# A softmax denominator carried by ones beside V, in a decoder layer with parallel mixers

## The chip, the cores and the metric

One Trainium2 chip, 8 NeuronCores, one sequence of the batch of 8 on each core, with no exchange between cores. The metric is the device time in microseconds of the slowest core. The engines of a core are TensorE (PE; its weight loads are shown as PEld), VectorE (DVE), ScalarE (ACT), GpSimd (POOL) and the sync engine (SP), which issues most transfers. They run side by side, each its own instructions strictly in program order, and wait for each other on semaphores.

## What is computed

The layer normalises x, projects it to six parts, runs a recurrent mixer (RG-LRU) on two of them and a dilated attention on q, k, v and a gate, normalises and joins both, projects, and adds the result to x. The attention mixes three patterns, weighted by their softmax denominators:

```python
DILATED_PATTERNS = ((128, 1), (512, 4), (2048, 16))
...
    p = jnp.exp(scores - m)
    denom = jnp.sum(p, axis=-1, keepdims=True)
    out = jnp.einsum('bhrnqk,bhrnkd->bhrnqd', p, vc.astype(jnp.float32)) / denom
    lse = (m + jnp.log(denom))[..., 0]
...
        outs, lses = zip(*[dilated_attention(qh, kh, vh, w, d) for (w, d) in DILATED_PATTERNS])
        wts = jax.nn.softmax(jnp.stack(lses, axis=0), axis=0)
        att = jnp.einsum('pbhs,pbhsd->bhsd', wts, jnp.stack(outs, axis=0))
        yb = att.transpose(0, 2, 1, 3).reshape(B, S, D_ATT).astype(x.dtype) * jax.nn.silu(gb)
        yb = rms_norm(yb, norm_att[l])
```

Weighting each pattern's output by its share of the denominators is the same as adding up all numerators and all denominators over the three patterns and dividing once. The kernel does that: 8 heads of 64, 2,048 positions, one running numerator and one running denominator per query and head.

## The kernel before

The program is a list of operations written in Python order; each names what it reads and writes, and the waits are worked out from that (class Prog). A matmul that reads a P buffer signals, since the buffer's next writer waits for it. A fence makes every engine wait for everything before it.

The stages follow each other. Setup and the input norm (to 125 us of the profiled execution); the recurrent mixer (to 318); q and k (lines 611 to 647): 32 blocks of 128 rows by 512 columns, each 8 matmuls on PE, two rotary products on DVE (T1, T2), their sum QR on POOL (line 631), and two blocks later four transposes on PE and a copy on ACT. In the fourth block rec_tail ends the recurrent mixer: 16 matmuls, two ACT passes, four multiplies on DVE (line 586). Then V (lines 650 to 658): 16 blocks, 8 matmuls and one ACT copy into V1 each. V1 is stored to DRAM (vscr) and read back in two other row orders: V2 (rows with stride 4), whose load runs during the gate projection (lines 664 to 668), and V3 (stride 16), whose load stands behind the fence of line 670, because V3 lies where the weights were. Then the attention loop, and after another fence the output projection.

The attention loop runs over items (c, j, kind): c is one of four groups of 512 queries, j one of four pairs of heads, and kinds 0 and 1 are the pattern of 128 (own block and the one before), 2 and 3 that of 512 with stride 4, 4 that of 2,048 with stride 16. Kind 3 doesn't exist for c = 0, so there are 76 items. Step t does at_a of item t and at_c of item t - 2. at_a: the scores of both heads on PE (line 726), their exponential on ACT into P (line 730), and a mask multiplied in place on DVE (line 738). at_c: the PV matmuls. The numerators of both heads go to one PSUM bank bN, head a to partitions 64a to 64a + 63 (line 775); a matmul with a matrix of ones (ones64, line 780) puts the denominators into a second bank bD in the same places. The first PV of the loop waits for V3; all PVs name V1, V2 and V3 as read.

With kind 4 a pair ends: ACT takes the logarithm of the denominators and the exponential of its negative (lines 787, 788), DVE multiplies into TN (line 789), POOL multiplies by the gate into YB4[j] (line 791), squares it and adds the squares up (lines 794 to 797). TN and LD have two buffers, YB4 four, P four. Four items after the last pair of a c, at_d (lines 806 to 815) sums the squares over partitions on PE, takes the root on ACT, and scales the four YB4 into yT on DVE.

Of the kernel before, what the change touches and what calls it, by code (L numbers as in the profile page):

```python
# [150 lines left out]
def build_program():  # L151
# [10 lines left out]
    vscr_d = nc.dram_tensor("vscr", [S, 512], BF16, kind="Internal").ap()  # L162
# [3 lines left out]
    with contextlib.ExitStack() as st:  # L166
# [429 lines left out]
        o_V = alloc(NB * 512 // 2)  # L596
        o_V2 = alloc(NB * 512 // 2)
        o_sgb = alloc(4 * S // 2)
        o_rt = o_yT + 4096
        QT = b16v(o_QT, 4 * S).rearrange("p (j t) -> p j t", j=4)  # L600
        KT = b16v(o_KT, 4 * S).rearrange("p (j t) -> p j t", j=4)
        V1 = b16v(o_V, NB * 512).rearrange("p (b h m) -> p b h m", b=NB, h=8)
        V2 = b16v(o_V2, NB * 512).rearrange("p (b h m) -> p b h m", b=NB, h=8)
# [46 lines left out]
        for blk in range(NB):  # L650
            b = it[0] % 4
            it[0] += 1
            for kc in range(8):
# [17 lines left out]
        OP("sync", lambda e: e.dma_start(out=V3.rearrange("p b h m -> p (b h m)"), in_=vscr_d.rearrange("(i r) e -> i (r e)", r=16)),  # L671
           reads=["vscr"], writes=["V3"], dma_sem="vs2")
        cur[0] = o_hT
        o_P = alloc(4 * 512)
        o_LD = alloc(2 * 512)
        o_TN = alloc(2 * 512)
        o_YB = alloc(4 * 512)
        o_SQ = alloc(512)
        o_SQS = alloc(512)
        o_SQB = alloc(256)  # L680
        o_RB = alloc(512)
        assert cur[0] <= o_W
        Pt = [b16v(o_P + s * 512, 1024).rearrange("p (a n) -> p a n", a=2) for s in range(4)]
        LD = [f32v(o_LD + s * 512, 512) for s in range(2)]
        RD = LD
        TN = [f32v(o_TN + s * 512, 512) for s in range(2)]
        YB4 = [f32v(o_YB + s * 512, 512) for s in range(4)]
# [29 lines left out]
        def at_a(i):  # L717
            c, j, kind = items[i]
            sb_ = (i % 2) * 2
            pt = i % 4  # L720
# [20 lines left out]
        def at_c(i):  # L741
            c, j, kind = items[i]
            pt = i % 4
            pair = c * 4 + j
            par = pair % 2
            bN, bD = 4 + 2 * par, 5 + 2 * par
            Pn = 128
            mms = []
            for a in range(2):
                h = 2 * j + a  # L750
                r0, r1 = a * 64, (a + 1) * 64
                mm = []
                if kind in (0, 1):
                    us = [u for u in range(4) if 4 * c + u - kind >= 0]
                    for u in us:
                        kb = 4 * c + u - kind
                        mm.append((bank(bN, 128 * u, 128 * u + 128, r0, r1), V1[:, kb, h, :], Pt[pt][:, a, 128 * u:128 * u + 128]))
                    lo = 128 * us[0]
                    mm.append((bank(bD, lo, 512, r0, r1), None, Pt[pt][:, a, lo:512]))
                elif kind in (2, 3):  # L760
                    ck = c - (kind - 2)
                    for r in range(4):
                        mm.append((bank(bN, r, 512, r0, r1)[:, ::4], V2[:, 4 * ck + r, h, :], Pt[pt][:, a, 128 * r:128 * r + 128]))
                        mm.append((bank(bD, r, 512, r0, r1)[:, ::4], None, Pt[pt][:, a, 128 * r:128 * r + 128]))
                else:
                    for r in range(16):
                        mm.append((bank(bN, r, 512, r0, r1)[:, ::16], V3[0:Pn, r, h, :], Pt[pt][0:Pn, a, 32 * r:32 * r + 32]))
                        mm.append((bank(bD, r, 512, r0, r1)[:, ::16], None, Pt[pt][0:Pn, a, 32 * r:32 * r + 32]))
                mms.append(mm)
            first = [[kind == 0, kind == 0], [kind == 0, kind == 0]]  # L770
            for idx in range(len(mms[0])):
                for a in range(2):
                    (of, lh, rh) = mms[a][idx]
                    if lh is not None:
                        OP("tensor", (lambda e, of=of, lh=lh, rh=rh, st=first[a][0]: e.matmul(of, lhsT=lh, rhs=rh, start=st, stop=False,  # L775
                                                                                            skip_group_check=True)),
                           reads=[("P", pt), "V1", "V2", "V3"], writes=[("pb", bN)])
                        first[a][0] = False
                    else:
                        OP("tensor", (lambda e, of=of, rh=rh, st=first[a][1]: e.matmul(of, lhsT=ones64[0:Pn, :], rhs=rh, start=st, stop=False,  # L780
                                                                                      skip_group_check=True)),
                           reads=[("P", pt), "ones64"], writes=[("pb", bD)])
                        first[a][1] = False
# [136 lines left out]
```

How the kernel before makes its waits and increments, by code:

```python
                def body(eng):  # L102
                    waited = {}
                    for i in per_eng[ename]:
                        o = ops[i]
                        need = {}
                        for d in o["deps"]:
                            od = ops[d]
                            need[od["sem"]] = max(need.get(od["sem"], 0), od["val"])
                        for s, v in need.items():
                            if waited.get(s, 0) < v:
                                eng.wait_ge(sems[s], v)
                                waited[s] = v
                        if o["fn"] is None:
                            continue
                        ins = o["fn"](eng)
                        if o["sem"] is not None:
                            if o["dma_sem"] is not None:
                                lst = ins if isinstance(ins, (list, tuple)) else [ins]
                                assert len(lst) == o["ndma"]
                                for x in lst:
                                    x.then_inc(sems[o["sem"]], 16)
                            else:
                                ins.then_inc(sems[o["sem"]], 1)
```

## Time and profile before

| | us |
|---|---|
| median of 2 runs | 719.83 (719.58 to 720.08) |
| profiled execution | 722.9 |
| its span, first to last instruction, slowest core | 721.4 |
| spans of the 8 cores | 708.2 to 721.4 |
| busy: PE / DVE / ACT / POOL | 499.2 / 324.0 / 307.7 / 183.5 |
| mean granted TensorE clock, slowest core | 0.818 |

The profile is of the slowest core. Busy time counts instructions under way, and those of PE overlap each other, so a busy PE need not be at its peak. Beside it stand the chain of work that ended last, which tells who was waited for, and the granted clock of TensorE as a share of its full 2.4 GHz, 0.5 being 1.2 GHz.

### The profile page before, as it was taken

What the parts mean: (1) busy time and instruction counts of PE and PEld (TensorE: products, weight loads), DVE (VectorE), ACT (ScalarE), POOL (GpSimd) and SP (SyncE); (2) the same over time, 40 slices, a digit from 0 to 9 for tenths busy, and PEclk for the clock granted to TensorE, in tenths of its full rate; (3) what the DMA queues carried; (4) which work ended last, traced back from release to release, by engine and by line L of the source; (5) the groups of instructions that cost most, each with busy time, mean ns of one, the idle gap of its engine ahead of it and who ended that gap; (6) DMA issues with size and microseconds to landing.
All of it is one profiled execution on the core that took longest, in us unless ns stands there. A gap on an engine that the chain in (4) does not pass through costs nothing.

```text
span 721.4 us, 11363 instructions; the slowest of 8 cores (708.2 to 721.4 us)
## 1 busy us (share of the span) xinstructions
PE 499.2 (69%) x4264; PEld 261.0 (36%) x4264; DVE 324.0 (45%) x366; ACT 307.7 (43%) x410; POOL 183.5 (25%) x128
## 2 busy tenths in 40 slices
PE   1877654875380933336899299958798887947995
PEld 0111242332130411112455144436566665733442
DVE  4211245143858558646666100016765566533443
ACT  2323650328273664713223134346666566532332
POOL 1000000000222213321566200003443242342665
PEclk9999755878596875658899699979988788778999
DMA  8999436000000060000000613330000000003896
GB/s 205 297 295 308 132 97 105 1 0 0 1 0 0 8 110 0 1 0 0 1 1 1 87 31 107 127 118 3 3 2 3 3 2 3 2 2 116 267 322 229
DMA packets 18711, 53.88 MB, mean 75 GB/s; under 512 B 1377, under 2 KB 9697, under 8 KB 17505
## 3 DMA queue, kind: packets, MB, share of 16 engines
q1 hardware_dynamic: 11378, 44.77, 18.7%
q0 software_dynamic: 7280, 8.39, 8.2%
q8 instruction: 35, 0.57, 0.3%
q14 instruction: 18, 0.15, 0.1%
HBM read 51.06 MB, written 10.49 MB: 85 GB/s over the span
## 4 chain that ended last, share of the span: by engine, by line
PE 56%; DVE 17%; DMA 10%; ACT 8%; issue 6%; POOL 1%; SPq 0%; POOLq 0%; DVEq 0%; ACTq 0%
PE ps L839 8%; PE ps L618 8%; DMA big<-w_ada 7%; PE ps L775 6%; PE ps L439 6%; PE ps L726 5%; PE ps L780 5%; DVE big L482 4%; PE ps L654 4%; PE ps L430 4%; PE ps L488 3%; PE ps L340 3%; ACT big L730 2%; DVE big L530 2%; DVE big L738 2%
## 5 line engine op out<-in xcount | busy, mean ns | idle before, releaser
L738 DVE TENSOR_TENSOR big<-big 128x1024 bf16<-128x1024 bf16 x76 | 77.4, 1033 | 115.4 <-ACT big L730 114.8
L730 ACT ACTIVATE big<-ps 128x1024 bf16<-128x1024 f32 x76 | 75.4, 1018 | 44.2 <-PE ps L726 31.2
L488 PE MATMUL ps<-big 128*128 128x512 f32 x64 | 41.4, 808 | 75.4 <-DVE big L482 75.4
L775 PE MATMUL ps<-big 128*64 128x32 bf16 (+1 forms) x984 | 79.9, 264 | 12.7 <-DVE big L738 7.8
L780 PE MATMUL ps<-big 128*64 128x32 bf16 (+3 forms) x800 | 80.6, 286 | 0.0
L618 PE MATMUL ps<-big 128*128 128x512 bf16 x256 | 65.2, 402 | 20.5 <-POOL big L544 18.3
L791 POOL TENSOR_TENSOR big<-big 128x512 f32<-128x512 f32 x16 | 23.4, 1460 | 178.2 <-DVE big L789 90.2
L340 PE MATMUL ps<-big 128*1 128x512 f32 x96 | 48.9, 665 | 27.0 <-DMA big<-w_ada 27.0
L439 PE MATMUL ps<-big 128*128 128x512 bf16 x256 | 59.1, 392 | 8.8 <-POOL big L422 8.8
L775 PEld LDWEIGHTS ps<-big 128*64 128x64 bf16 x984 | 54.9, 137 | 25.1 <-issue 23.1
L726 PE MATMUL ps<-big 64*128 64x32 bf16 (+1 forms) x984 | 53.1, 257 | 14.5 <-ACT big L730 13.4
L839 PE MATMUL ps<-big 128*128 128x512 bf16 x256 | 58.6, 388 | 5.9 <-DVE big L813 4.4
L488 PEld LDWEIGHTS ps<-big 128*128 128x128 f32 x64 | 16.2, 264 | 97.5 <-issue 97.2
L631 POOL TENSOR_TENSOR big<-big 128x512 bf16<-128x512 f32 x32 | 40.7, 1273 | 42.1 <-PE ps L618 25.0
L780 PEld LDWEIGHTS ps<-big 128*64 128x64 bf16 x800 | 51.2, 143 | 0.0
L542 POOL TENSOR_TENSOR big<-big 128x1024 bf16<-128x1024 f32 x8 | 17.7, 2212 | 131.2 <-DVE big L530 131.2
L726 PEld LDWEIGHTS ps<-big 64*128 64x128 bf16 x984 | 36.4, 139 | 33.0 <-issue 32.3
L643 ACT ACTIVATE big<-ps 128x512 bf16<-128x512 bf16 x32 | 19.1, 597 | 66.7 <-PE ps L640 66.7
L854 POOL TENSOR_TENSOR big<-big 128x1024 f32<-128x1024 f32 x16 | 37.6, 2347 | 34.0 <-DVE big L851 18.0
L482 DVE SCALAR_TENSOR_TENSOR big<-big 128x1024 f32<-128x1024 f32 x24 | 41.4, 1724 | 2.5
L618 PEld LDWEIGHTS ps<-big 128*128 128x128 bf16 x256 | 24.9, 103 | 48.0 <-issue 27.4
L439 PEld LDWEIGHTS ps<-big 128*128 128x128 bf16 x256 | 25.6, 100 | 44.8 <-issue 17.8
(118 smaller groups left out, 686.0 us busy)
## 6 DMA issues: line engine op xcount, KB each, us to landing
big<-x SPq DMA_DIRECT2D x32, 512.0 KB, 6.1
big<-w_ada SPq DMA_DIRECT2D x8, 1536.0 KB, 18.1
out<-big SPq DMA_DIRECT2D x16, 512.0 KB, 4.0
big<-w_in POOLq DMA_DIRECT2D x6, 1024.0 KB, 14.0
big<-vscr SPq DMA_DIRECT2D x2, 2048.0 KB, 8.1
big<-w_out POOLq DMA_DIRECT2D x1, 2048.0 KB, 17.2
vscr<-big SPq DMA_DIRECT2D x1, 2048.0 KB, 10.3
big<-wbd SPq DMA_DIRECT2D x1, 512.0 KB, 6.5
```

What stands on the lines that cost most here:

```text
L340: OP("tensor", (lambda e, n=n: e.matmul(bank(n, 0, 512, 0, 1), lhsT=smc(SM_SC + kc), rhs=wada_sl[s][:, n * 512:(n + 1) * 512], start=(kc = ...
L439: OP("tensor", (lambda e, kc=kc, b=b, tc=tc: e.matmul(bank(b), lhsT=Wsl[s_][:, kc, cj * 128:(cj + 1) * 128], rhs=hT[:, kc, tc * 512:(tc + ...
L482: OP("vector", (lambda e, k=k: e.scalar_tensor_tensor(out=XC, in0=X[:, 1 + k + t0:1 + k + t0 + TH_], scalar=cw(k), in1=XC, op0=ALU.mult, o ...
L488: OP("tensor", (lambda e, g=g, q=q, b=b: e.matmul(bank(b), lhsT=wbd[:, g * 4 + cj, :], rhs=XC[:, q * 512:(q + 1) * 512], start=True, stop= ...
L618: OP("tensor", (lambda e, kc=kc: e.matmul(bank(b), lhsT=hT[:, kc, blk * 128:(blk + 1) * 128], rhs=Wsl[s][:, kc, :], start=(kc == 0), stop= ...
L631: OP("gpsimd", (lambda e: e.tensor_tensor(out=QR[r], in0=T1[r], in1=T2[r], op=ALU.add)), reads=[("T1", r), ("T2", r)], writes=[("QR", r)])
L726: OP("tensor", (lambda e, lh=lh, rh=rh, lo=lo, hi=hi, M=M, a=a: e.matmul(bank(sb_ + a, lo, hi, 0, M), lhsT=lh, rhs=rh, start=True, stop=Tr ...
L730: OP("scalar", (lambda e: e.activation(out=Pt[pt][0:Pn], in_=sview, func=AF.Exp, scale=0.125)), reads=[("pb", sb_), ("pb", sb_ + 1)], writ ...
L738: OP("vector", (lambda e: e.tensor_tensor(out=pv, in0=pv, in1=mview, op=ALU.mult)), reads=[("P", pt), "maskT"], writes=[("P", pt)])
L775: OP("tensor", (lambda e, of=of, lh=lh, rh=rh, st=first[a][0]: e.matmul(of, lhsT=lh, rhs=rh, start=st, stop=False, skip_group_check=True)) ...
L780: OP("tensor", (lambda e, of=of, rh=rh, st=first[a][1]: e.matmul(of, lhsT=ones64[0:Pn, :], rhs=rh, start=st, stop=False, skip_group_check= ...
L839: OP("tensor", (lambda e, h=h, ec=ec: e.matmul(bank(b0 + h), lhsT=yT[:, ec, blk * 128:(blk + 1) * 128], rhs=woutb[:, ec, h * 512:(h + 1) * ...
```

## The change

Each head's V tile grows from 64 to 128 columns: V1 and V2 hold V in one half and ones in the other (head 0: V first, head 1: ones first). One matmul of 128 output partitions then gives numerator and denominator of a head, in one bank per head; the separate matmuls with ones64 go away for kinds 0 to 3. Kind 4 keeps V3 with 64 columns and both matmuls. Head 0 now has its numerator in partitions 0 to 63 and its denominator in 64 to 127 of bank bA, head 1 the other way round in bank bB.

What comes with it: V1 is filled with ones by one memset on POOL, issued in the fourth block of the q and k stage. The V copy becomes two half copies into V1 and a third, packed one into a staging tile VP, from which 16 stores of 128 KB fill a second DRAM copy vscr2 for V3. vscr is 4 MB instead of 2. V2 has 4 MB, lies where hT lay, and is loaded behind the fence. P has three buffers instead of four, LD, TN and YB one each. The logarithm and TN are done in two halves of 64 partitions. Since YB has one buffer, a tensor_scalar on DVE (line 810) stores YB times the norm weight to yT at the end of every pair, and at_d multiplies yT in place.

```diff
+        V2 = b16v(o_hT, NB * 1024).rearrange("p (b h m) -> p b h m", b=NB, h=8)
...
             if i == 3:
                 rec_tail()
+                OP("gpsimd", lambda e: e.memset(V1.rearrange("p b h m -> p (b h m)"), 1.0), writes=[("V", b) for b in range(NB)],
+                   extra=[tail_last[0]])
...
+            OP("scalar", (lambda e, pv=pv, v1b=v1b: e.activation(out=v1b[:, :, 0, 0:64], in_=pv[:, :, 0, :], func=AF.Copy)),
                reads=[("pb", b)], writes=[("V", blk)])
+            OP("scalar", (lambda e, pv=pv, v1b=v1b: e.activation(out=v1b[:, :, 1, 64:128], in_=pv[:, :, 1, :], func=AF.Copy)),
+               reads=[("pb", b)], writes=[("V", blk)])
+            vs_ = blk % 2
+            OP("scalar", (lambda e, b=b, vs_=vs_: e.activation(out=VP[vs_], in_=bank(b), func=AF.Copy)),
+               reads=[("pb", b)], writes=[("VP", vs_)])
+            OP("sync", (lambda e, blk=blk, vs_=vs_: e.dma_start(out=vscr2_d[blk * 128:(blk + 1) * 128, :], in_=VP[vs_])),
+               reads=[("VP", vs_)], writes=["vscr2"], dma_sem="vp%d" % vs_)
...
         p.fence(ALL_E)
+        OP("sync", lambda e: e.dma_start(out=V2.rearrange("p (n r) h m -> p n (r h m)", n=4),
+                                         in_=vscr_d.rearrange("(n i r) e -> i n (r e)", n=4, r=4)),
+           reads=["vscr"], writes=["V2"], dma_sem="vs1")
+        OP("sync", lambda e: e.dma_start(out=V3.rearrange("p b h m -> p (b h m)"), in_=vscr2_d.rearrange("(i r) e -> i (r e)", r=16)),
+           reads=["vscr2"], writes=["V3"], dma_sem="vs2")
...
                     for r in range(4):
-                        mm.append((bank(bN, r, 512, r0, r1)[:, ::4], V2[:, 4 * ck + r, h, :], Pt[pt][:, a, 128 * r:128 * r + 128]))
-                        mm.append((bank(bD, r, 512, r0, r1)[:, ::4], None, Pt[pt][:, a, 128 * r:128 * r + 128]))
+                        mm.append((bank(b_, r, 512)[:, ::4], V2[:, 4 * ck + r, h, :], Pt[pt][:, a, 128 * r:128 * r + 128]))
...
+            OP("scalar", lambda e: e.activation(out=LD[64:128, :], in_=bank(bA, 0, 512, 64, 128), func=AF.Ln),
+               reads=[("pb", bA)], writes=["LDa"])
+            OP("scalar", lambda e: e.activation(out=LD[0:64, :], in_=bank(bB, 0, 512, 0, 64), func=AF.Ln),
+               reads=[("pb", bB)], writes=["LDb"])
+            OP("scalar", lambda e: e.activation(out=LD, in_=LD, func=AF.Exp, scale=-1.0), reads=["LDa", "LDb"], writes=["RD", "LDa", "LDb"])
+            OP("vector", lambda e: e.tensor_tensor(out=TN[0:64, :], in0=bank(bA, 0, 512, 0, 64), in1=LD[64:128, :], op=ALU.mult),
+               reads=[("pb", bA), "RD"], writes=["TNa"])
+            OP("vector", lambda e: e.tensor_tensor(out=TN[64:128, :], in0=bank(bB, 0, 512, 64, 128), in1=LD[0:64, :], op=ALU.mult),
+               reads=[("pb", bB), "RD"], writes=["TNb"])
+            OP("gpsimd", (lambda e: e.tensor_tensor(out=YB, in0=TN, in1=sgb[:, j, c * 512:(c + 1) * 512], op=ALU.mult)),
+               reads=["TNa", "TNb", ("sgb", j)], writes=["YB"])
...
+            OP("vector", (lambda e: e.tensor_scalar(out=yT[:, 4 + j, c * 512:(c + 1) * 512], in0=YB, scalar1=ppc(PP_NATT + j), scalar2=None,
+                                                    op0=ALU.mult)),
+               reads=["YB", "pp"], writes=[("yT", 4 + j)])
```

What VectorE does in the loop, before; L738 is the mask, L789 TN:

```order
L738 TENSOR_TENSOR big<-big 128x1024
L789 TENSOR_TENSOR big<-ps,big 128x512
L738 TENSOR_TENSOR big<-big 128x1024 x5
L789 TENSOR_TENSOR big<-ps,big 128x512
L738 TENSOR_TENSOR big<-big 128x1024 x5
```

And with the change; L753 is the mask, L799 and L801 the halves of TN, L810 the new tensor_scalar, which reads what POOL makes of TN:

```order
L753 TENSOR_TENSOR big<-big 128x1024
L799 TENSOR_TENSOR big<-ps,big 64x512
L801 TENSOR_TENSOR big<-ps,big 64x512
L810 TENSOR_SCALAR big<-big 128x512
L753 TENSOR_TENSOR big<-big 128x1024 x5
L799 TENSOR_TENSOR big<-ps,big 64x512
L801 TENSOR_TENSOR big<-ps,big 64x512
```

Between one pair's masks and the next there are now three instructions instead of one, the last of which reads a product of POOL.

POOL around the q and k stage, with the change; L545 ends the recurrent mixer, L635 is the rotary sum QR (L631 before, 32 in a row), L616 the memset:

```order
L543 TENSOR_TENSOR big<-big 128x1024
L545 TENSOR_TENSOR big<-big 128x1024
L635 TENSOR_TENSOR big<-big 128x512 x3
L616 MEMSET big 128x16384
L635 TENSOR_TENSOR big<-big 128x512 x29
L262 DMA big<-w_in 128x8x512 x2
```

The memset stands ahead of the fourth of the 32 sums. SP's transfers between the input and the output stage, before (L659 store of V1, L661 load of V2, L671 load of V3):

```order
L347 DMA big<-x 128x1024 x9
L659 DMA vscr<-big 128x16x512
L661 DMA big<-vscr 128x4x2048
L671 DMA big<-vscr 128x8192
L831 DMA big<-x 128x1024 x3
```

And with the change (L670 stores of VP, L672 store of V1, L681 load of V2, L684 load of V3):

```order
L348 DMA big<-x 128x1024 x9
L670 DMA vscr2<-big 128x512 x16
L672 DMA vscr<-big 128x16x1024
L681 DMA big<-vscr 128x4x4096
L684 DMA big<-vscr2 128x8192
L846 DMA big<-x 128x1024 x3
```

The order of store and loads is the same; 16 stores come ahead, and the fence now stands between L672 and L681, where it stood between L661 and L671.

## Rows read from the trace of the kernel before

**Rows 1.** The page, chain of waits: share of the span by engine.
```profile
PE 56%; DVE 17%; DMA 10%; ACT 8%; issue 6%; POOL 1%; SPq 0%; POOLq 0%; DVEq 0%; ACTq 0%
```
**Rows 2.** Timeline of PE: start us, us, engine, line, operation, count, wait before it.
```profile
485.75 0.22 PE L775 MATMUL ps<-big 128*64 128x32 bf16 x2
...
574.60 0.22 PE L775 MATMUL ps<-big 128*64 128x32 bf16 x2
...
581.21 0.34 PE L775 MATMUL ps<-big 128*64 128x128 bf16 x2 [0.52 <-DVE big L738]
...
581.62 0.57 PE L780 MATMUL ps<-big 128*64 128x128 bf16 x2
581.83 0.57 PE L775 MATMUL ps<-big 128*64 128x128 bf16 x2
...
585.42 0.22 PE L775 MATMUL ps<-big 128*64 128x32 bf16 x2
...
587.43 0.41 PE L775 MATMUL ps<-big 128*64 128x128 bf16 x8
...
639.32 0.26 PE L775 MATMUL ps<-big 128*64 128x32 bf16 x2
```
**Rows 3.** Timeline of ACT in the same period.
```profile
577.07 0.60 ACT L787 ACTIVATE big<-ps 128x512 f32<-128x512 f32 x1 [1.19 <-PE ps L775]
577.76 0.63 ACT L788 ACTIVATE big<-big 128x512 f32<-128x512 f32 x1
```
**Rows 4.** Timeline of DVE in that period and the next.
```profile
578.49 0.69 DVE L789 TENSOR_TENSOR big<-ps,big 128x512 f32<-128x512 f32 x1 [1.81 <-PE ps L780]
579.40 4.77 DVE L738 TENSOR_TENSOR big<-big 128x1024 bf16<-128x1024 bf16 x3 [0.22 <-ACT big L730]
...
590.22 0.69 DVE L738 TENSOR_TENSOR big<-big 128x1024 bf16<-128x1024 bf16 x1
```
**Rows 5.** Windows: us; busy PE, PEld, DVE, ACT, POOL; TensorE clock; DMA share, GB/s.
```profile
581.20:584.60 3.40, 3.40 (x36) 2.82 (x38) 2.98 (x2) 1.45 (x2) 2.29 (x2) 0.52 0.00 0
```
**Rows 6.** Timeline of POOL in that period.
```profile
579.33 1.18 POOL L791 TENSOR_TENSOR big<-big 128x512 f32<-128x512 f32 x1 [8.11 <-DVE big L789]
580.65 1.31 POOL L796 TENSOR_TENSOR big<-big 128x512 f32<-128x512 f32 x1
```
**Rows 7.** Groups by line and shape: busy us, mean ns, idle before, releaser.
```profile
L806 DVE CAST big<-big 128x512 bf16<-128x512 f32 x4 | 1.7, 420 | 4.0 <-POOL big L797 4.0
```
**Rows 8.** Timeline of DVE, POOL and PE around the recurrent tail.
```profile
333.13 9.14 DVE L586 SCALAR_TENSOR_TENSOR big<-big 128x2048 bf16<-128x2048 bf16 x4 [6.37 <-ACT big L584]
...
343.67 3.75 POOL L631 TENSOR_TENSOR big<-big 128x512 bf16<-128x512 f32 x3 [15.50 <-DVE big L628]
...
345.09 0.59 PE L640 MATMUL ps<-big 128*128 128x128 bf16 x4 [6.46 <-POOL big L631]
```
**Rows 9.** Groups by line and shape on POOL: the memsets.
```profile
L264 POOL MEMSET big<- 128x256 f32 x1 | 0.3, 311 | 0.4 <-POOLq L152 0.4
...
L272 POOL MEMSET big<- 128x128 bf16 x1 | 0.2, 204 | 0.0
...
L273 POOL MEMSET big<- 128x64 bf16 x1 | 0.2, 151 | 0.0
```
**Rows 10.** Timeline of SP's queue and PE at the start of the attention loop.
```profile
471.46 0.33 SPq L671 DMA_DIRECT2D big<-vscr  x1
...
479.98 0.64 PE L775 MATMUL ps<-big 128*64 128x128 bf16 x8 [4.89 <-DMA big<-vscr]
```
**Rows 11.** The page, transfer rate of the core in 40 slices of the span.
```profile
GB/s 205 297 295 308 132 97 105 1 0 0 1 0 0 8 110 0 1 0 0 1 1 1 87 31 107 127 118 3 3 2 3 3 2 3 2 2 116 267 322 229
```
**Rows 12.** The chain that ended last, in order of time: start us, us, what.
```profile
412.53 30.23 PE ps L654 x128
```
**Rows 13.** DMA issues: KB each, median us from issue to landing.
```profile
vscr<-big SPq DMA_DIRECT2D x1, 2048.0 KB, 10.3
...
big<-maskT SPq DMA_DIRECT2D x1, 128.0 KB, 2.9
```

More of the change, by code:

```diff
@@ L595, in build_program @@
         o_KT = alloc(4 * S // 2)
-        o_V = alloc(NB * 512 // 2)
-        o_V2 = alloc(NB * 512 // 2)
+        o_V = alloc(NB * 1024 // 2)
         o_sgb = alloc(4 * S // 2)
+        o_spare = cur[0]
+        VP = [b16v(o_spare + s_ * 256, 512) for s_ in range(2)]
         o_rt = o_yT + 4096
@@ L670, in build_program @@
         p.fence(ALL_E)
[L671 to L677, printed above, removed]
+        OP("sync", lambda e: e.dma_start(out=V2.rearrange("p (n r) h m -> p n (r h m)", n=4),
[3 more added lines that the diff above has]
+           reads=["vscr2"], writes=["V3"], dma_sem="vs2")
+        cur[0] = o_spare
+        o_P = alloc(3 * 512)
+        o_LD = alloc(512)
+        o_TN = alloc(512)
+        o_SQB = alloc(256)
+        assert cur[0] <= NW
+        cur[0] = o_cs
+        o_YB = alloc(512)
         o_SQ = alloc(512)
         o_SQS = alloc(512)
-        o_SQB = alloc(256)
         o_RB = alloc(512)
[L682 to L687, printed above, removed]
+        assert cur[0] <= o_cs + 2 * NB * 64
+        NPT = 3
+        Pt = [b16v(o_P + s * 512, 1024).rearrange("p (a n) -> p a n", a=2) for s in range(NPT)]
+        LD = f32v(o_LD, 512)
+        TN = f32v(o_TN, 512)
+        YB = f32v(o_YB, 512)
         SQ4 = f32v(o_SQ, 512)
@@ L719, in at_a @@
             sb_ = (i % 2) * 2
-            pt = i % 4
+            pt = i % NPT
             Pn = 128
@@ L773, in at_c @@
                     (of, lh, rh) = mms[a][idx]
[L774 to L783, printed above, removed]
+                    OP("tensor", (lambda e, of=of, lh=lh, rh=rh, st=first[a]: e.matmul(of, lhsT=lh, rhs=rh, start=st, stop=False,
+                                                                                     skip_group_check=True)),
+                       reads=[("P", pt), "V1", "V2", "V3", "ones64"], writes=[("pb", bk[a])])
@@ L784, in at_c @@
+                    first[a] = False
             if kind != 4:
                 return
[L786 to L790 removed]
@@ L804, in at_d @@
             par = pair % 2
-            bN, bD = 4 + 2 * par, 5 + 2 * par
+            bD = 4 + 2 * par
             OP("vector", lambda e: e.tensor_copy(out=SQB, in_=SQS), reads=["SQS"], writes=["SQB"])
```

53 lines of the change are left out of this document (22 added, 31 removed).

## Prediction

> **What bounds the kernel now.** I read the chain of waits first, by engine [rows 1]: TensorE carries 56% of it, so I looked for the stages where TensorE itself is held. The attention loop is the one that the change rewrites. Its rhythm is the group of 64 small matmuls with which a pair (c, j) ends, the PV of kind 4; I call its first matmul P4. The first P4 starts at 485.75 and the last at 639.32, with 14 between [rows 2]: 15 periods in 153.57 us, 10.24 us each.
>
> One period, 574.60 to 585.42, shows what sets it. All times are row starts. P4 at 574.60 [rows 2]; the logarithm of its denominators at 577.07 and the exponential at 577.76 [rows 3]; the product TN on VectorE at 578.49, then the mask of kind 2 at 579.40 [rows 4]; TensorE starts the PV of kind 2 at 581.21, after 0.52 us of waiting for that mask; the next P4 at 585.42 [rows 2]. So 6.61 us pass from P4 to the PV of kind 2 and 4.21 from there to the next P4. While the first part runs, TensorE does scores and PVs of kinds 0 and 1 with room to spare. What is put on the path ACT, VectorE, mask lengthens the period; what is taken from the PVs of kinds 0 and 1 does not shorten it.
>
> **The PV matmuls.** 288 of the 1,784 PV matmuls go (64 for kinds 0 and 1, 224 for kinds 2 and 3). But the two heads write separate halves of the partitions, and the rows show them running at once: the 8 PV matmuls of 128 columns of kind 0 take 0.41 us in all [rows 2], pipeline included, where 8 x 128 columns in a row at 2.4 GHz are 0.43. So a head pair costs 128 columns. Before: 4 pairs of 128 and one of 512, that is 1,024 columns for kind 0 or 1, and 8 pairs of 128, 1,024 again, for kind 2 or 3. After: 8 matmuls of 128 over the whole array, 1,024 columns. Halving the count saves no column. For kinds 2 and 3, pairs start 0.21 us apart (581.62, 581.83 [rows 2]) at a granted clock of 0.52 [rows 5], about 1.2 GHz, at which 128 columns are 0.107: two clocks a column, where kind 0 needs one. Their output is written with a stride of 4. Whether one full-array matmul with that stride needs two clocks or one, no row shows. I take two (nothing saved; the stride is what differs from kind 0), and one as the other bound: 8 x 0.107 = 0.86 less where both PVs run slow, some 1.65 us in each of the 12 five-kind periods, 20 us.
> The Trainium skill says in "PSUM — Partial Sum Buffer", Specifications (TRN2), that any non-contiguous access pattern slows matmuls significantly. By that rule the stride stays the price and the sum below stands, 795; were the price that of two halves written at once, the sum would be 775.
>
> **The path that grows, per period.** After P4 come two logarithms, each on 64 partitions and 512 columns, then the exponential. No row has 64 partitions; by the row of 128 x 512 the extra one is 0.60 [rows 3] (bounds: 0.30, if half the partitions were half the time, and 0.60). TN likewise becomes two, +0.69 (0.35 to 0.69) [rows 4]. Then the new tensor_scalar on VectorE (line 810) needs YB from POOL and stands ahead of the mask in VectorE's order, with that mask and the four behind it queued after it; for the mask TensorE waits. From TN to the mask it was 0.91 us (578.49 to 579.40). Now: last TN to YB's start 0.84 (578.49 to 579.33), YB and its handover 1.32 (579.33 to 580.65, when POOL's next begins) [rows 6], the tensor_scalar 0.42 by the cast of the same shape [rows 7]: 2.58, +1.67. The mask itself then takes to the PV what it took, 1.81 (579.40 to 581.21), since POOL's squaring runs beside it as YB did; a mask alone takes 0.69 (590.22 [rows 4]). Sum: +0.60 +0.69 +1.67 = +2.96. That holds where today's period waits for the mask. In the period after 590.22 the mask is not late today, so the same future length adds more, up to about 3.6. I take 3.2 x 15 = **+48.0** (bounds 15 x 1.9 = 29 and 15 x 3.6 = 54).
> What is late next: with the PV of kind 2 later, scores of kinds 0 and 1 of the next pair follow it on TensorE, and nothing catches up, since the loop is a closed chain. Three P buffers instead of four cost nothing: the exponential of item t then needs the PV of item t-3, which stands ahead of the scores of item t on TensorE anyway. One YB, LD and TN instead of several cost nothing more, since the tensor_scalar already waits.
>
> **The memset of V1.** It stands on POOL ahead of the fourth rotary sum and waits for the recurrent tail. Today that sum starts at 343.67, after 15.5 us idle, and TensorE restarts at 345.09 after 6.46 us of waiting for POOL [rows 8]. The tail's last multiply ends at 333.13 + 9.14 = 342.27 [rows 8]; the memset starts there, with a handover some 1.3 us ahead of 343.67. Its length: from 64 to 128 bf16 elements the rows grow by 53 ns, 0.83 ns each [rows 9]; 16,384 of them are 13.6, plus 0.1: 13.7. Bounds: by bytes of the largest row, 32 x 0.311 = 9.9; by its elements, 64 x 0.311 = 19.9. TensorE can do nothing else meanwhile, as the transposes are in its order: 13.7 - 1.3 = **+12.4** (8.6 to 18.6).
>
> **V2 and V3.** V2 now lies in hT's space and can be loaded only behind the fence, and V1's copy is 4 MB. Today the one load behind the fence (V3, 2 MB) is issued at 471.46 and the first PV starts at 479.98, after 4.89 us of waiting for it [rows 10]. Now 6.29 MB are issued there on SP, and every PV waits for both V2 and V3, the first one too. Lower bound: 6.29 MB at the best slice of the page, 322 GB/s [rows 11], 19.5, plus the 1.9 by which today's 8.4 us (471.46 to the PV, less a handover) exceeds 2.1 MB at that rate: 21.4. Upper: three times 8.4, 25.1. Near the lower end, as both are in flight together: 22.0, **+13.6** (13.0 to 16.7).
>
> **Edits at nothing.** V's evacuation has three ACT passes instead of one, about 1.2 to 1.8 us by 0.60 each [rows 3] against 1.89 for a block's matmuls (30.23 us for 16 [rows 12]); if the staging tile VP's 128 KB store, by a load of that size 2.9 us [rows 13], held ACT, the stage would grow by up to 8. The 4 MB store takes up to 2 x 10.3 = 20.6 [rows 13], inside the 28.7 us from the end of that stage (442.76 [rows 12]) to the issue behind the fence (471.46 [rows 10]). At the end, one logarithm and one TN more: **+1.3**.
>
> **Sum.** 48.0 + 12.4 + 13.6 + 1.3 = 75.3 us. The profiled execution took 722.9 us and would take 798.2; the runs' median is 719.83, 3.1 below it, so 795.1.
>
> **Rivals.**
> *The strided PVs or the half-width operations get cheaper* (one clock a column, -20, or Ln and TN at half price, -1 a period, -15 to -19): about 776. For: their rows do not exist. Against: nothing contiguous changed in the output's stride. 0.18.
> *POOL's squaring goes first.* The tensor_scalar and the squaring are released by the same event, and beside POOL today's masks take 1.59 us each (4.77 for three [rows 4]) against 0.69 alone. If the squaring goes ahead, the tensor_scalar ends a squaring later, up to 1.3 (the step 579.33 to 580.65 is POOL's measure) x 15 = 20: 815. The Trainium skill, "SBUF — State Buffer", SBUF: two separate sides, calls the port shared by VectorE and GpSimd an exclusive lock, held for a whole instruction by whichever starts first; it leaves the order open, and the trace has no such pair. 0.17.
> *The V stage is held by its stores* (+8): 803. Against: 2.9 us plus a pass of 0.60 fits in two blocks, 3.8. 0.06.
> *Not slower: the matmul count is what TensorE pays.* Place: PVs of kinds 2 and 3; price 0.107 us for each of 288 removed, 31 us; with the masks' hold covered, 719.8 + 27.3 - 30.8 = 716. It decides only if the longer mask path stays under TensorE's work, that is under 6.09 us from P4; it needs 9.6, and today's 6.61 already makes TensorE wait 0.52. 0.03.
> *The change doesn't do what it says*: the count does fall, as the code shows; the columns don't, which is the forecast.
>
> **How the numbers follow.** Forecast 795, own range 782 to 808, 0.55; cheaper operations 776, 0.18; squaring first 815, 0.17; stores 803, 0.06; not slower 716, 0.03; the rest 0.01. The range 766 to 818 leaves out the last two and the far ends of the memset and the cheap side, under 0.2. Over 2% (14.4 us, about what a measurement can tell) slower: 0.95; within 2%: 0.03; faster: 0.02.
>
> **What would show it.** Periods of P4 near 13 to 14 us, with VectorE idle before line 810 for POOL and TensorE idle before the PV of kind 2 for the mask; kinds 2 and 3 still 0.2 us a matmul at the low clock; a memset of 13 to 14 us with TensorE idle beside it; the first PV some 22 us behind the V2 issue. Wrong if the PVs of kinds 2 and 3 shrink to half, if line 810 costs no wait, or if the first PV starts before both loads land.

## The result, and the profile after

The changed kernel takes 815.0 us in the median (813.18 to 817.88), against 720.41 for the kernel before on the same chip: a ratio of 1.131, with an interval of 1.1287 to 1.1334. It is slower, inside the range of 766 to 818 and outside the forecast's own 782 to 808. The forecast of 795 was 20 too low.

| | before | after |
|---|---|---|
| profiled execution | 722.9 | 814.3 |
| its span, slowest core | 721.4 | 812.8 |
| issue of the first load behind the fence | 471.46 | 483.48 |
| first P4 | 485.75 | 511.39 |
| last P4 | 639.32 | 728.17 |

From these rows the 91.4 us are laid out: +12.0 up to the fence, +13.6 from there to the first P4 (27.91 for 14.29), +63.2 for the 15 periods (216.78 for 153.57), +2.5 from the last P4 to the end. The matmuls that the change saves show up nowhere with a minus. The first and the last P4 of the changed kernel, from the timeline of PE:

```profile
511.39 1.56 PE L787 MATMUL ps<-big 128*64 128x32 bf16 x64
...
728.17 1.92 PE L787 MATMUL ps<-big 128*64 128x32 bf16 x64
```

The memset, on POOL and PE. What was [15.50] of idle time on POOL and [6.46] on PE in [rows 8] reads now:

```profile
340.98 13.75 POOL L616 MEMSET big<- 128x16384 bf16 x1 [14.22 <-DVE big L587]
354.69 3.70 POOL L635 TENSOR_TENSOR big<-big 128x512 bf16<-128x512 f32 x3
```
```profile
356.09 0.58 PE L644 MATMUL ps<-big 128*128 128x128 bf16 x4 [18.88 <-POOL big L635]
```

TensorE waits 18.88 - 6.46 = 12.42 us longer. Then the two loads behind the fence, on SP's queue, and the first PV on PE, where [rows 10] had 471.46 and 479.98 with 4.89 of waiting:

```profile
483.48 0.36 SPq L681 DMA_DIRECT2D big<-vscr  x1
483.90 0.50 SPq L684 DMA_DIRECT2D big<-vscr  x1
```
```profile
505.73 1.01 PE L787 MATMUL ps<-big 128*128 128x128 bf16 x8 [18.79 <-DMA big<-vscr]
```

One period of the loop, from the timeline of PE, then ACT, DVE and POOL. It answers to [rows 2 to 6]:

```profile
638.93 1.52 PE L787 MATMUL ps<-big 128*64 128x32 bf16 x64
...
649.50 1.87 PE L787 MATMUL ps<-big 128*128 128x128 bf16 x8 [3.85 <-DVE big L753]
651.29 0.61 PE L741 MATMUL ps<-big 64*128 64x128 bf16 x8
651.83 1.89 PE L787 MATMUL ps<-big 128*128 128x128 bf16 x8
653.65 0.61 PE L741 MATMUL ps<-big 64*128 64x128 bf16 x8
654.19 0.99 PE L787 MATMUL ps<-big 128*64 128x32 bf16 x30
```
```profile
641.41 0.59 ACT L794 ACTIVATE big<-ps 64x512 f32<-64x512 f32 x1 [1.21 <-PE ps L787]
642.03 0.59 ACT L796 ACTIVATE big<-ps 64x512 f32<-64x512 f32 x1
642.71 0.63 ACT L798 ACTIVATE big<-big 128x512 f32<-128x512 f32 x1
```
```profile
643.45 0.68 DVE L799 TENSOR_TENSOR big<-ps,big 64x512 f32<-64x512 f32 x1 [2.45 <-ACT big L798]
644.16 0.69 DVE L801 TENSOR_TENSOR big<-ps,big 64x512 f32<-64x512 f32 x1
646.33 1.36 DVE L810 TENSOR_SCALAR big<-big 128x512 bf16<-128x512 f32 x1 [1.47 <-POOL big L803]
647.61 2.95 DVE L753 TENSOR_TENSOR big<-big 128x1024 bf16<-128x1024 bf16 x3
```
```profile
645.06 1.16 POOL L803 TENSOR_TENSOR big<-big 128x512 f32<-128x512 f32 x1 [11.10 <-DVE big L801]
646.36 1.04 POOL L808 TENSOR_TENSOR big<-big 128x512 f32<-128x512 f32 x1
647.54 1.26 POOL L809 TENSOR_TENSOR big<-big 128x512 f32<-128x512 f32 x1
```

Read it down the path: the logarithm starts 2.48 us behind P4 as before, two of them follow 0.62 apart, and two halves of TN 0.71 apart. Then VectorE is idle for 1.47 us, waiting for POOL. A tensor_scalar of 1.36 us runs beside POOL's squaring, the mask follows, and TensorE restarts after 3.85 us of waiting. From P4 to the PV of kind 2 it is 10.57 us (6.61 before), from there to the next P4 4.69 (4.21). Over the loop the groups by line and shape say the same:

```profile
L787 PE MATMUL ps<-big 128*128 128x128 bf16 x472 | 72.0, 349 | 77.6 <-DVE big L753 58.8 <-DMA big<-vscr 18.8
...
L810 DVE TENSOR_SCALAR big<-big 128x512 bf16<-128x512 f32 x16 | 21.6, 1349 | 22.9 <-POOL big L803 22.9
```

TensorE waits 58.8 us for the mask in front of PV matmuls. The windows (us; busy PE, PEld, DVE, ACT, POOL; TensorE clock; DMA share, GB/s) show the PVs of kinds 2 and 3 at the lower clock, and 0.70 over the loop:

```profile
649.40:653.70 4.30, 4.20 (x26) 3.22 (x28) 1.64 (x3) 1.02 (x1) 0.00 (x0) 0.50 0.02 4
511.40:729.00 217.60, 138.67 (x2363) 110.70 (x2363) 105.92 (x131) 99.57 (x122) 46.86 (x41) 0.70 0.01 2
```

### The profile page after: what moved, and what is told of

Its sections match the earlier page's. It is cut to its first block, busy times and chain, and to the rows that moved or that the text cites. A ratio compares the mean times of both kernels' runs of the same rounds, so it can differ in the third digit from the quotient of the medians.

```text
span 812.8 us, 11033 instructions; the slowest of 8 cores (806.2 to 812.8 us)
## 1 busy us (share of the span) xinstructions
PE 508.1 (63%) x3976; PEld 271.0 (33%) x3976; DVE 338.8 (42%) x398; ACT 327.6 (40%) x458; POOL 185.3 (23%) x129
## 4 chain that ended last, share of the span: by engine, by line
PE 49%; DVE 18%; DMA 11%; ACT 9%; issue 9%; POOL 2%; SPq 0%; DVEq 0%; POOLq 0%; ACTq 0%
PE ps L787 10%; PE ps L622 7%; DMA big<-w_ada 7%; PE ps L854 6%; PE ps L440 5%; PE ps L741 5%; DVE big L483 4%; PE ps L658 4%; PE ps L431 3%; ACT big L745 3%; PE ps L489 3%; DVE big L753 3%; DMA big<-vscr 3%; PE ps L341 2%; DVE big L531 2%
## 5 line engine op out<-in xcount | busy, mean ns | idle before, releaser
L787 PE MATMUL ps<-big 128*64 128x32 bf16 (+1 forms) x1496 | 98.5, 257 | 77.6 <-DVE big L753 58.8
L753 DVE TENSOR_TENSOR big<-big 128x1024 bf16<-128x1024 bf16 x76 | 61.4, 838 | 146.1 <-ACT big L745 146.1
L787 PEld LDWEIGHTS ps<-big 128*64 128x64 bf16 (+1 forms) x1496 | 79.3, 136 | 91.1 <-issue 90.1
L803 POOL TENSOR_TENSOR big<-big 128x512 f32<-128x512 f32 x16 | 18.6, 1161 | 269.2 <-DVE big L801 269.2
L635 POOL TENSOR_TENSOR big<-big 128x512 bf16<-128x512 f32 x32 | 40.5, 1268 | 27.4 <-PE ps L622 25.8
L622 PEld LDWEIGHTS ps<-big 128*128 128x128 bf16 x256 | 25.2, 103 | 48.4 <-issue 28.1
L440 PEld LDWEIGHTS ps<-big 128*128 128x128 bf16 x256 | 25.6, 100 | 44.6 <-issue 17.6
L629 DVE TENSOR_TENSOR big<-ps,big 128x512 f32<-128x512 f32 x32 | 22.1, 690 | 42.3 <-PE ps L644 32.9
L854 PEld LDWEIGHTS ps<-big 128*128 128x128 bf16 x256 | 24.8, 99 | 40.0 <-issue 14.0
```

The lines of the kernel that those rows point to most:

```text
L440: OP("tensor", (lambda e, kc=kc, b=b, tc=tc: e.matmul(bank(b), lhsT=Wsl[s_][:, kc, cj * 128:(cj + 1) * 128], rhs=hT[:, kc, tc * 512:(tc + ...
L622: OP("tensor", (lambda e, kc=kc: e.matmul(bank(b), lhsT=hT[:, kc, blk * 128:(blk + 1) * 128], rhs=Wsl[s][:, kc, :], start=(kc == 0), stop= ...
L635: OP("gpsimd", (lambda e: e.tensor_tensor(out=QR[r], in0=T1[r], in1=T2[r], op=ALU.add)), reads=[("T1", r), ("T2", r)], writes=[("QR", r)])
L753: OP("vector", (lambda e: e.tensor_tensor(out=pv, in0=pv, in1=mview, op=ALU.mult)), reads=[("P", pt), "maskT"], writes=[("P", pt)])
L787: OP("tensor", (lambda e, of=of, lh=lh, rh=rh, st=first[a]: e.matmul(of, lhsT=lh, rhs=rh, start=st, stop=False, skip_group_check=True)), r ...
L854: OP("tensor", (lambda e, h=h, ec=ec: e.matmul(bank(b0 + h), lhsT=yT[:, ec, blk * 128:(blk + 1) * 128], rhs=woutb[:, ec, h * 512:(h + 1) * ...
```

## The experiments

Twelve kernels, each beside runs of the kernel before on the same chip. The figure behind each time is its ratio to the kernel before, with the interval. A difference from the changed kernel (815.0) is one between medians of different chips; the kernel before has medians of 719.2 to 720.5 on them, so such a difference holds to about 1.3 us.

**The memset moved behind the q and k stage.**
```diff
-                OP("gpsimd", lambda e: e.memset(V1..., 1.0), ...)       # in qk_a, i == 3
...
         load_w(5, 1)
+        OP("gpsimd", lambda e: e.memset(V1..., 1.0), ...)
```


> The changed kernel with one edit: the memset of V1 stands on POOL behind the two weight loads that follow the last rotary sum, where POOL has nothing to do, instead of ahead of the fourth rotary sum. Theory: the memset cost TensorE 12.4 us in the q and k stage (18.88 us of waiting for POOL against 6.46 before the change), so the time falls by 12 to 13, to about 802, with TensorE's wait back near 6.5. Rival: the first V copy now waits for the memset (13.75 us), and what the q and k stage gains the V stage gives back; then the time falls by less than 5.

802.56 us, 1.1153 of before (1.1133 to 1.1173): 12.4 less than the changed kernel. TensorE's wait in the q and k stage is back to 6.46. The memset takes as long as it did, but TensorE is waiting for the weights of V meanwhile. Timeline of POOL, then PE in both stages:

```profile
403.23 13.78 POOL L652 MEMSET big<- 128x16384 bf16 x1
```
```profile
345.80 0.59 PE L642 MATMUL ps<-big 128*128 128x128 bf16 x4 [6.46 <-POOL big L633]
...
412.27 17.98 PE L658 MATMUL ps<-big 128*128 128x512 bf16 x69 [9.91 <-DMA big<-w_in]
```

V's first matmul starts when the weights have landed, 4.7 us before the memset ends (417.01). The first copy into V1 does wait for the memset, until 417.10, but the stage's matmuls take 30.71 us where they took 30.54.

All of its cost was its place.

**The tensor_scalar three steps later, behind the masks.**
```diff
-            OP("vector", ... e.tensor_scalar(out=yT[...], in0=YB, ...))      # in at_c
...
+        def at_ts(i):                                                      # same operation, kind 4
...
-        pipeline(len(items), [(0, at_a), (2, at_c), (6, at_d)])
+        pipeline(len(items), [(0, at_a), (2, at_c), (5, at_ts), (6, at_d)])
```


> The changed kernel with one edit: the tensor_scalar that reads POOL's YB stands three items later in VectorE's order, behind the masks of kinds 2, 3 and 4, instead of ahead of them. Theory: its place is what holds the loop, so the way from P4 to the PV of kind 2 falls from 10.6 to about 7 us, 15 periods by some 3.7, and the time by 50 to 58, to about 760. Rival: the loop is longer because of the new form of the PVs and TensorE's lower clock; then less than 10 is gained.

762.08 us, 1.058 (1.0561 to 1.0599): 53 less. The mask follows TN at once, and the PV of kind 2 waits 0.17 us for it, not 3.85. Timeline of DVE, then PE:

```profile
635.74 0.69 DVE L801 TENSOR_TENSOR big<-ps,big 64x512 f32<-64x512 f32 x1
636.46 3.70 DVE L753 TENSOR_TENSOR big<-big 128x1024 bf16<-128x1024 bf16 x3
640.09 1.48 DVE L815 TENSOR_SCALAR big<-big 128x512 bf16<-128x512 f32 x1
```
```profile
637.30 1.60 PE L787 MATMUL ps<-big 128*128 128x128 bf16 x8 [0.17 <-DVE big L753]
```

53 of the loop's 63.2 us came from one instruction that stood in front of masks that don't need it.

**POOL's squaring held until the mask of kind 2 is done; the tensor_scalar stays in its place.**
```diff
+            mask_op[i] = OP("vector", ... in1=mview, op=ALU.mult ...)
...
-                OP("gpsimd", ... e.tensor_tensor(out=SQS, in0=YB, in1=YB, op=ALU.mult), ...)      # in at_c
...
+                OP("gpsimd", ... e.tensor_tensor(out=SQS, in0=YB, in1=YB, op=ALU.mult), ..., extra=[mask_op[min(i + 3, len(items) - 1)]])
...
+        pipeline(len(items), [(0, at_a), (2, at_c), (4, at_sq), (6, at_d)])
```


> The changed kernel with one edit: POOL's squaring and summing wait for the mask of kind 2 instead of following YB at once; the tensor_scalar stays ahead of that mask. Theory: VectorE and POOL keep each other out, so without the squaring beside them the tensor_scalar falls from 1.36 to about 0.42 us and the mask behind it to 0.69, some 1.9 us in each of 15 periods: 28 less, about 787. Rival: the tensor_scalar of this shape takes 1.36 by itself; then the mask alone gets shorter, and under 12 is gained.

791.94 us, 1.1004 (1.0986 to 1.1021): 23 less, not 28. Timeline of DVE, then PE:

```profile
633.17 0.49 DVE L807 TENSOR_SCALAR big<-big 128x512 bf16<-128x512 f32 x1 [1.47 <-POOL big L805]
633.57 2.73 DVE L755 TENSOR_TENSOR big<-big 128x1024 bf16<-128x1024 bf16 x3
```
```profile
634.40 1.87 PE L789 MATMUL ps<-big 128*128 128x128 bf16 x8 [1.89 <-DVE big L755]
```

With POOL silent the tensor_scalar takes 0.49 and not 1.36, and the mask reaches TensorE in 0.83 (633.57 to 634.40) where it took 1.89 (647.61 to 649.50). The wait of 1.47 for YB stays, as nothing was done about it. In a period like the one shown above POOL's work behind YB costs the path twice: the squaring 0.87 at the tensor_scalar, the adding up 1.06 at the mask. In 4 of the 15 periods, the first of each c, POOL has nothing to add up, and there the mask takes no more than 0.83 in the changed kernel either. That accounts for most of what is missing from the expected 28.

**The PV matmuls alone undone: 1,784 of them again, all else as changed.**
```diff
-                        mm.append((bank(b_, r, 512)[:, ::4], V2[:, 4 * ck + r, h, :], Pt[pt][:, a, 128 * r:128 * r + 128]))
...
+                        mm.append((bank(b_, r, 512, nr[0], nr[1])[:, ::4], V2[:, 4 * ck + r, h, nr[0]:nr[1]], rhs))
+                        mm.append((bank(b_, r, 512, dr[0], dr[1])[:, ::4], ones64, rhs))
```


> The changed kernel with the PV matmuls alone undone: numerator and denominator are again separate matmuls of 64 output columns, written to the same places of the same two banks; 1,784 PV matmuls instead of 1,496, all else as changed. Theory: the two halves run at once and no column is saved by joining them, so the time stays within 5 us of 815. Rival: the count is what counts; then the 288 matmuls cost 0.1 each, 29 us, and the time is about 844.

815.98 us, 1.1342 (1.132 to 1.1364): the same as the changed kernel. Timeline of PE:

```profile
651.50 1.92 PE L791 MATMUL ps<-big 128*64 128x128 bf16 x16 [3.89 <-DVE big L753]
```

Sixteen matmuls in two halves take 1.92 us, eight over the whole array 1.87. What the change set out to save is worth nothing here, and the loss does not come from it.

**The PVs of kinds 2 and 3 write side by side.**
```diff
-                        mm.append((bank(b_, r, 512)[:, ::4], V2[...], ...))
+                        mm.append((bank(b_, 128 * r, 128 * r + 128), V2[...], ...))
```


> The changed kernel, with the PV matmuls of kinds 2 and 3 writing 128 columns side by side and not with a stride of 4; their sums land at the wrong queries, so the output is not the reference's. All else, the count and the columns too, stays. Theory: these matmuls take two clocks a column because of the stride of their output in PSUM, whether in two halves or over the whole array; side by side they take one, 8 of them about 0.95 us in place of 1.87 at the low clock, and since both PVs lie on the path from the mask of kind 2 to the next P4, 0.9 to 1.8 us leave each of the 12 periods with kinds 2 and 3: 11 to 22 us, 793 to 804. Rival: the price is not the stride's (the read of V2 and P, or the weight load of a whole array); then 8 matmuls stay at 1.87 and the time at 815 within 3 us.

798.31 us, 1.1071 (1.1016 to 1.1127): 16.7 less. Timeline and window:

```profile
639.91 1.01 PE L787 MATMUL ps<-big 128*128 128x128 bf16 x8 [3.88 <-DVE big L753]
```
```profile
639.90:642.40 2.50, 2.49 (x26) 1.91 (x28) 1.06 (x2) 0.76 (x1) 0.00 (x0) 0.50 0.00 0
```

At the same clock (0.50) eight matmuls take 1.01 us in place of 1.87, with the same count, columns and operands. The stride of 4 in the output is what costs the second clock per column.

**No load of V2.**
```diff
-        V2 = b16v(o_hT, NB * 1024).rearrange(...)
-        OP("sync", lambda e: e.dma_start(out=V2..., in_=vscr_d...), ...)
+        V2 = V1
```


> The changed kernel without the load of V2: the PVs of kinds 2 and 3 read V1 in place of V2, so their rows come in the wrong order and the output is not the reference's; the 4 MB store stays, and behind the fence only V3 is loaded. Theory: the two loads behind the fence cost 13.7 us more than V3's alone did; without V2 the first PV starts some 8.5 us behind V3's issue, and not 22: 815 - 13.7 = 801.3, within 3 us. Rival: the scores ahead of the first PV, or V3's own load behind 16 small stores, hold the start anyway; then less than 10 us are gained, 805 or more.

801.48 us, 1.1137 (1.1098 to 1.1175): 13.5 less. V3 is issued at 483.69, and the first PV starts 9.6 us later, where the changed kernel had 22.25 (483.48 to 505.73) and the kernel before 8.52 (471.46 to 479.98):

```profile
493.28 1.01 PE L784 MATMUL ps<-big 128*128 128x128 bf16 x8 [6.14 <-DMA big<-vscr]
```

By these rows the load of V2 holds the first PV for 12.7 us. The other 1.1 by which this kernel starts later than the kernel before was not looked into.

**One logarithm and one product in place of two.**
```diff
-            ... e.activation(out=LD[64:128, :], in_=bank(bA, 0, 512, 64, 128), func=AF.Ln) ...
-            ... e.activation(out=LD[0:64, :], in_=bank(bB, 0, 512, 0, 64), func=AF.Ln) ...
+            ... e.activation(out=LD, in_=bank(bA), func=AF.Ln, scale=1e-20, bias=1.0) ...
...
+            ... e.tensor_tensor(out=TN, in0=bank(bA), in1=LD, op=ALU.mult) ...      # for both halves
```


> The changed kernel with one logarithm over 128 partitions of bank A, scaled so that it gives a constant, and one product over 128 partitions: the second half's logarithm and product are left out, and the division is by a constant, so the output is not the reference's. Theory: two operations of 64 partitions take as long as two of 128, so one logarithm (0.62 with its gap) and one product (0.71) leave the path from P4 to the mask of kind 2 in each of 15 periods, and the tail: 16 x 1.33 = 21 us, so 794, within 5 us. Rival: the path is held by POOL and the mask and not by these; then less than 8 us, 807 or more.

793.05 us, 1.1018 (1.098 to 1.1056): 22 less. Timeline of ACT:

```profile
645.36 0.60 ACT L794 ACTIVATE big<-ps 128x512 f32<-128x512 f32 x1 [1.16 <-PE ps L787]
```

128 partitions take 0.60 where each half took 0.59. Splitting the denominators over two banks bought two full-price operations.

**Memset late and tensor_scalar late together** (the first two edits).

> The changed kernel with two of its costs moved at once: the memset of V1 behind the weight loads at the end of the q and k stage, and the tensor_scalar three steps later, behind the masks of kinds 2, 3 and 4. Theory: the memset and the loop lie in different stages, so the gains of the two separate runs add up: 815.0 - 12.4 - 53 = 749.6, within 3 us; what is left above the kernel before, some 30 us, is the loads (13.7), the tail (1.3) and about 1 us per period of attention. Rival: the time given back in one stage is taken again in a later one (a wait that was hidden by it); then more than 755.

750.03 us, 1.0389 (1.0323 to 1.0455). The two gains add up to within 1 us (815.0 - 12.4 - 53 is 749.6); they lie in different stages and neither hid a wait of the other.

**Three P buffers in the kernel before.**
```diff
-            pt = i % 4
+            pt = i % 3
```


> The kernel before with three P buffers in place of four, and nothing else of the change. Theory: the exponential of item t then needs the PV of item t - 3, which stands ahead of the scores of item t in TensorE's order, so nothing is waited for that wasn't: 719.8 within 2 us. Rival: the exponential waits for the last PV's signal, some 1 us behind the matmuls, in each pair: 16 us more, up to 736.

719.44 us, 0.9999 (0.998 to 1.0018). The lost buffer costs nothing in this kernel; in the changed one it was not tried alone.

**Fewer signals, in the kernel before.** The traces had raised a question that no term of the sum had asked: why does the logarithm start 2.43 to 2.53 us behind P4 in the first 15 pairs of both kernels, though the 64 matmuls are done after 1.5 to 1.9? In the last pair it follows their end closely: 1.36 behind P4 where they take 1.24 (kernel before), 2.01 where they take 1.92 (changed kernel: 728.17 to 730.19). The last pair's matmuls have no later writer of P, so all but the last of them don't signal.
```diff
-                           reads=[("P", pt), "V1", "V2", "V3"], writes=[("pb", bN)])
+                           reads=([("P", pt)] if idx in (0, len(mms[0]) - 1) else []) + ["V1", "V2", "V3"], writes=[("pb", bN)])
...
-                           reads=[("P", pt), "ones64"], writes=[("pb", bD)])
+                           reads=([("P", pt)] if idx in (0, len(mms[0]) - 1) else []) + ["ones64"], writes=[("pb", bD)])
```


> The kernel before, with only the first and the last PV matmul of each head and group naming P as read, so that 4 of the 64 matmuls of kind 4 signal a semaphore and not all 64; what is computed stays as it was, and TensorE runs in order, so the last one's signal covers the others. Theory: the logarithm starts 2.47 us behind P4 since 64 increments of the semaphore come in one after the other, some 38 ns each; in the last pair, whose matmuls don't signal, it starts 1.36 us behind P4 (639.32 to 640.68). With the change it starts about 1.4 us behind P4 in all pairs, and the path from P4 to the mask of kind 2 shortens by up to 1.1 us in each of 15 periods: 8 us where only the 0.52 us that TensorE waits is given back, 16 us where all is, so 703 to 712. Rival: 2.47 us are the matmuls' own time (64 small ones with a stride of 16 in their output); then the logarithm stays at 2.4 to 2.5 and the time within 2 us of 719.8.

700.96 us, 0.9708 (0.9654 to 0.9762): 19.6 us below the kernel before on the same chip (720.53). P4 at 562.21, and on ACT:

```profile
563.55 0.60 ACT L787 ACTIVATE big<-ps 128x512 f32<-128x512 f32 x1
```

That is 1.34 us behind P4, as the theory says; over the 15 periods it is 1.33 to 2.58, and 0.90 earlier than before on average, 13.5 us in all. The gain went past its upper end, 16: the 15 periods shrank by 20.8 us (132.76, from 484.83 to 617.59), 12.2 of them between P4 and the PV of kind 2, where the logarithm lies, and 8.6 from there to the next P4, where it does not. The second part fits the clock: TensorE is granted 0.91 over the loop, where the kernel before had 0.82 over its own, and the PVs of kinds 2 and 3 take 1.06 us in most periods here, 1.6 to 1.92 in most of the kernel before. The edit thins the signals of kinds 0 to 3 too; but where both kernels have the full clock (1.00), in the second period, that part takes the same (1.57 from 500.09 to 501.66 before, 1.56 from 496.43 to 497.99 here). Windows of the changed signals, then of the kernel before:

```profile
480.00:618.00 138.00, 118.24 (x2701) 90.34 (x2703) 94.05 (x103) 93.03 (x109) 58.72 (x41) 0.91 0.01 3
```
```profile
480.00:640.00 160.00, 136.77 (x2725) 106.03 (x2727) 94.20 (x103) 92.91 (x109) 58.61 (x41) 0.82 0.01 2
```

**Fewer signals, in the changed kernel** (the same edit at line 789).

> The changed kernel, with only the first and the last PV matmul of each head and group naming P as read. Theory: the logarithm comes some 1.1 us earlier behind P4 in each of 15 periods, and since here the mask of kind 2 is waited for 3.9 us in each of them, the whole of it is gained: 815 - 16 = 799, within 4 us. Rival: the matmuls' own time; then 815 within 3 us.

803.98 us, 1.1141 (1.1071 to 1.1211): 11 less, not 16. Here the logarithm starts between 1.35 and 2.09 behind P4, 1.77 on average and so 0.72 earlier, which over 15 periods is 10.8; the periods themselves shrank by 8.5 (208.28 for 216.78). P4 at 521.44 and 561.96, from the timelines of PE and ACT:

```profile
521.44 1.92 PE L787 MATMUL ps<-big 128*64 128x32 bf16 x64
...
561.96 1.20 PE L787 MATMUL ps<-big 128*64 128x32 bf16 x64
```
```profile
523.45 0.59 ACT L794 ACTIVATE big<-ps 64x512 f32<-64x512 f32 x1 [0.74 <-PE ps L787]
...
563.02 1.00 ACT L745 ACTIVATE big<-ps 128x1024 bf16<-128x1024 f32 x1
564.05 0.59 ACT L794 ACTIVATE big<-ps 64x512 f32<-64x512 f32 x1
```

At the lower clock (0.50 over the first group) the 64 matmuls themselves take 1.9 us, and then they hold the logarithm; the expectation had taken their fast time. In three periods (561.96, 619.08, 676.96) they are done after 1.20, and ACT is still at an exponential, behind the operations of at_d. The mechanism stands; its size depends on the clock and on what stands ahead of the logarithm on ACT.

**All three edits in the changed kernel.**

> The changed kernel with the memset late, the tensor_scalar late, and only the first and the last PV matmul of each head and group naming P as read. Theory: 749.6 by the first two; with the tensor_scalar late TensorE waits for the exponential of kind 4 and only 0.2 us for the mask of kind 2, so the earlier logarithm gives back less than 1.1 us a period: 735 to 745. It should stay above 720, since the loads (13.7) and the tail are untouched. Rival: the loop takes all of the 1.1 us: 733.

734.25 us, 1.0176 (1.0113 to 1.024): just under the range, and close to the rival's 733. Against the run with the first two edits (750.03) the thinner signals gave back 15.8, nearly all of the 1.1 a period. With its misplaced work moved and its signals thinned, the change still costs 33 us against the same signals in the kernel before (700.96): 13.9 up to the first P4 (498.76 for 484.83), 16.6 for the loop's periods (149.35 for 132.76), 2.3 from the last P4 to the end.

## Why the prediction was right, and where it was off

**PV matmuls, nothing saved: right.** Count undone, time unchanged; the two clocks a column come from the stride, shown by taking the stride away. The rival with one clock a column (775 to 776) needed that, and it did not come. The rule that the prediction took from the Trainium skill, "PSUM — Partial Sum Buffer", Specifications (TRN2), holds here: 1.87 with the stride against 1.01 without. The count rival (716) is out.

**Memset, +12.4: right** (12.42 of waiting; 13.75 long for 13.7). **Loads, +13.6: right** (13.6 from rows; leaving V2 out gives 13.5 by the medians and 12.7 by the rows). **The end, +1.3: too low; it was +2.5.** The operations that it counted do cost that: from the first logarithm of the last pair to the first output matmul it is 13.04 for 11.79 (730.19 to 743.23, 640.68 to 652.47). The logarithm itself starts 2.01 behind P4 and not 1.36, since the 64 matmuls ahead of it run at a clock of 0.50 and not 0.98, and 0.6 more lies behind the first output matmul. **V's passes and stores, nothing: right.** The V stage takes 30.54 where [rows 12] had 30.23, from the chain of the changed kernel:

```profile
424.14 30.54 PE ps L658 x128
```

So the stores rival (803) is out. Half-width operations at full price: right, 0.59 and 0.69.

**The loop, +48.0: right in mechanism, off in size; it was +63.2, beyond its own upper bound of 54.** The step that failed is "the tensor_scalar 0.42 by the cast of the same shape" [rows 7]. The mask starts 1.28 behind the tensor_scalar in the period shown and 1.27 on average: 0.85 more in each of 15 periods, 12.7 of the loop's miss of 15.2. POOL's squaring, released by the same event and under way beside it, is the cause: held back, it leaves the tensor_scalar at 0.49, with the mask 0.40 behind its start (633.17 to 633.57). That is the rival "POOL's squaring goes first" in what it costs, 0.85 and not 1.3; that the squaring went first is not shown. The other steps, in the period shown: second logarithm +0.61 (0.60), second half of TN +0.71 (0.69), last TN to YB 0.90 (0.84), YB and handover 1.27 (1.32), mask to PV 1.89 (1.81). The 0.42 came from a cast that ran with POOL idle; the row for an operation on VectorE beside POOL was in the same group of rows as the mask, 1.59 beside POOL for 0.69 [rows 4], and the prediction used it for the mask and for the rival, not in this step. The part from the PV of kind 2 to P4, which the prediction left as it was, takes 4.16 on average for 3.97, 2.8 us in all; it was not separated further.

**From the profile to the median, and luck.** The profiled execution of before was 3.1 above the median of the runs shown; of the changed kernel it is 0.7 below its own. That is 3.8 of the 19.9 us. It is also why the rival's 815 was met so closely: its sum was some 95 us where the trace has 91.4, and this made up for it.

**The port that VectorE and POOL share.** The prediction says that the trace has no such pair, and reads the mask at 590.22 as one that runs alone. But instructions of the two engines do start close together there. POOL's product starts 0.13 behind that mask and takes 1.59, while the mask keeps its 0.69 [rows 4]; at 579.33 the product starts 0.07 ahead of a mask and takes 1.18 [rows 6], and the mask takes 1.65. Timelines of POOL and DVE of the kernel before:

```profile
590.35 1.59 POOL L791 TENSOR_TENSOR big<-big 128x512 f32<-128x512 f32 x1 [6.72 <-DVE big L789]
```
```profile
579.40 1.65 DVE L738 TENSOR_TENSOR big<-big 128x1024 bf16<-128x1024 bf16 x1 [0.22 <-ACT big L730]
```

This agrees with the Trainium skill, "SBUF — State Buffer", SBUF: two separate sides, which gives the shared port to whichever starts first. In the changed kernel the lead is too small to tell who that is: the tensor_scalar's row starts at 646.33, before the squaring's 646.36, and yet it is the tensor_scalar that lasts 0.87 longer (1.36 for 0.49), as if most of the squaring's 1.04 had to end first.

## What to carry to other kernels

An engine's program order is a queue: before a new instruction that waits on another engine is put into it, look at what stands behind it and who waits for that; 53 of 95 us here were undone by moving one line. Count columns and output strides, not matmuls: two half-array matmuls at once cost here what one over the whole array costs (1.92 and 1.87 us for a group). Size a new operation by a row that ran beside the same neighbours as it will, not by one of the same shape that ran alone.

## What the runs showed that was not expected

**Signals queue up.** With each of the 64 matmuls of kind 4 signalling, the logarithm starts 2.43 to 2.53 us behind the first one, whether the 64 take 1.5 or 1.9 us; an estimate from that is 2.47 / 64 = 39 ns for each signal. With four of them signalling it starts as soon as the matmuls are done and ACT is free, 1.34 at the full clock. The Trainium skill, "TensorE: Matmul & The Clock Gate", The cost: per-tile semaphore tail, says that increments go one after the other, at 26.3 ns, and that one on the last is enough. The runs fit that order and bear out the remedy; the estimate from them is the larger step.

**With shorter waits the clock was higher, too.** In the fewer-signals kernel the periods shrank by 12.2 us in the part where the logarithm lies and by 8.6 in the part behind it (20.8 in all), at a granted clock of 0.91 over the loop and not 0.82; that the clock made the 8.6 is argued from these numbers and the one pair of periods at equal clock, and no run held it fixed. In the changed kernel the loop fell the other way, to 0.70.
